# Gate and up products as seven block products a pair, with sums of blocks on GpSimd and the row norm behind down

## Chip, cores, metric

One core of one Trainium2 chip. The metric is the device time in microseconds of the whole program; single executions of it are compared by their median.

## The reference

The program is two layers of one block and two of another, on 512 tokens of width 1024, in float32. What matters here are its six feed-forwards, each behind a row norm and with a residual add:

```python
def _rms_norm(x, g):
    xf = x.astype(jnp.float32)
    y = xf * lax.rsqrt(jnp.mean(xf * xf, axis=-1, keepdims=True) + NORM_EPS)
    return y.astype(x.dtype) * g

def _swiglu(x, w_gate, w_up, w_down):
    return (jax.nn.silu(x @ w_gate) * (x @ w_up)) @ w_down
...
        x = x + 0.5 * _swiglu(_rms_norm(x, norm_ffn1[l]), ffn1_w_gate[l], ffn1_w_up[l], ffn1_w_down[l])
```

The hidden width is 2816, that is 22 tiles of 128. Four feed-forwards (two in each layer of the first kind) have this form. The two of the other layers pass the gate through a causal convolution of three taps along the tokens, with a bias, ahead of the SiLU. Between the feed-forwards stand the mixers (a recurrence, attention, a short convolution, gated linear attention, sparse attention) with their input and output projections; the change leaves their arithmetic alone.

## The kernel before

**Layout.** Activations are held with the features on the 128 partitions and the 512 tokens along the row; the residual `x_res` is eight such tiles. Every product reads its weights from memory one tile of 128 output features at a time, 1024 or 1408 input features wide.

**Three matmuls for one.** TensorE multiplies in a rounded form of float32. Each weight tile is therefore split: ScalarE copies it to a rounded high part (line 483), VectorE subtracts to get the low part, in place over the raw tile (line 534). The source is split in the same way. A chunk of 128 input features then takes three matmuls of 128x512: high by high, high by low, low by high (lines 453 to 455).

**The chain.** The function `chain` (line 338) runs a list of products in one block of five engine programs that meet only through semaphores; each engine works its list in order. The kinds are *gated* (a gate tile and an up tile in turn, 22 of each), *residual* (w_out, a_out, b_out, and down) and *projected* (w_in and the like). The sync engine's queue loads tiles into four slots; a load waits until the tile that was there has been multiplied. ScalarE and VectorE split the tiles of the next unit before they work on the output of the present one.

**A gated pair** is 2 x 8 x 3 matmuls into two banks. VectorE multiplies the gate and the up bank by the row norm `rstd` (lines 865 and 866; with taps 868 and 869, then 871, 873 and 875 for the taps), ScalarE applies SiLU (851 or 853), VectorE multiplies the two (878), ScalarE rounds the result to `hid_hi` (855) and VectorE makes `hid_lo` (880). All 22 hidden tiles are kept, split, before down begins.

**Down** takes each output tile as two weight tiles of 11 chunks and one bank of 66 matmuls. The method `add_residual` adds the bank to `x_res` (832) and makes the next product's source: times the gain (836), high part on ScalarE (824), low part (838), and the sum of squares (826, 844). The norm itself is one matmul with ones, a logarithm and an exponential; it is applied behind the next product.

**GpSimd** does nothing in feed-forwards. In the w_in products it shifts tokens (`shift_tokens`, lines 641 to 645) by tensor-tensor and tensor-scalar instructions of 128x512, beside VectorE's work on the same product. A memory product (`w_mem`) has 256 columns in place of 512 and is otherwise made the same way. The chains that begin behind a mixer take their first two tiles from loads issued in the mixer (`load_ahead`, line 1392).

**Order by hand.** The order on ScalarE and VectorE is the order of the calls in the two `body` functions of `chain`. It decides what is behind a waiting instruction.

## Time and profile before

| | us |
|---|---|
| median of 3 executions | 3426.71 |
| lowest and highest | 3426.07, 3429.78 |
| span of the profiled execution | 3422.6 |
| its own time beside that | not listed; the median is 4.1 above the span |
| TensorE busy | 3326.1 |
| VectorE busy | 1746.2 |
| ScalarE busy | 1271.6 |
| GpSimd busy | 334.0 |

The profile's span runs from the first to the last instruction of one execution. The time of an execution has a few microseconds around it. A busy time is the union of an engine's instructions. Matmuls are pipelined: each is listed with its full length, while the next one starts earlier, so the cost of one is the distance between two starts.

### The profile page before, as it was taken

Reading aid. Unit: us, or ns where it says so; the run is one execution under the profiler, and the core shown is the slowest. Engines: PE = TensorE matmul, PEld = TensorE weight load, DVE = VectorE, ACT = ScalarE, POOL = GpSimd, SP = SyncE. Lnnn points to the kernel's source line nnn. Section 1 sums busy time; section 2 is a strip of 40 time slices with the busy share of each in tenths; the row PEclk is TensorE's granted clock in tenths of the full one; section 3 lists DMA queues with packets and bytes.
Section 4 is the critical chain, followed back from the end, with each engine's and each line's share of the span. In section 5 each row is a group of like instructions: output and inputs, shape, how many; then the busy total and the mean of one; then the engine's idle time right before and its main releaser. Section 6 shows DMA issues by size and latency. Waiting matters only on the chain. (4 is left out here: it accounts for less than half of the span.)

```text
span 3422.6 us, 52494 instructions
## 1 busy us (share of the span) xinstructions
PE 3326.1 (97%) x21166; PEld 2725.5 (80%) x21166; DVE 1746.2 (51%) x2634; ACT 1271.6 (37%) x1871; POOL 334.0 (10%) x277
## 2 busy tenths in 40 slices
PE   7999999899999999999999999989999998899998
PEld 5888879788888888878878888877888876678886
DVE  4444365564443444355474443456665354766652
ACT  3222356742223222245753232335233242643221
POOL 0000224500000000051610000010000001400000
PEclk9999999999999999999999999999999999999999
DMA  3233320033332223231013332322323241023232
GB/s 112 93 97 104 110 80 10 15 102 98 93 106 91 94 96 105 92 104 38 16 62 98 94 104 97 124 68 74 98 94 108 87 138 72 14 93 97 93 109 76
DMA packets 73608, 295.76 MB, mean 86 GB/s; under 512 B 8160, under 2 KB 9056, under 8 KB 72288
## 3 DMA queue, kind: packets, MB, share of 16 engines
q1 hardware_dynamic: 73440, 293.32, 26.1%
q8 instruction: 131, 2.15, 0.3%
q14 instruction: 37, 0.30, 0.0%
HBM read 291.19 MB, written 2.10 MB: 86 GB/s over the span
## 5 line engine op out<-in xcount | busy, mean ns | idle before, releaser
L453 PE MATMUL bank<-src_hi,tile_hi 128*128 128x512 f32 x2736 | 1078.7, 394 | 6.0 <-DVE tile_lo L534 4.7
L455 PE MATMUL bank<-src_hi,tile_lo 128*128 128x512 f32 x2736 | 1065.8, 390 | 0.0
L454 PE MATMUL bank<-src_lo,tile_hi 128*128 128x512 f32 x2736 | 1065.6, 389 | 0.0
L534 DVE TENSOR_TENSOR tile_lo<-raw_tiles,tile_hi 128x1024 fp32r<-128x1024 f32 (+1 forms) x486 | 625.2, 1311 | 75.6 <-ACT tile_hi L483 59.3
L453 PEld LDWEIGHTS bank<-src_hi,tile_hi 128*128 128x128 f32 x2736 | 514.2, 188 | 126.2 <-issue 12.5
L454 PEld LDWEIGHTS bank<-src_lo,tile_hi 128*128 128x128 f32 x2736 | 514.4, 188 | 111.7 <-issue 6.7
L455 PEld LDWEIGHTS bank<-src_hi,tile_lo 128*128 128x128 f32 x2736 | 514.3, 188 | 107.9
L483 ACT ACTIVATE tile_hi<-raw_tiles 128x1024 fp32r<-128x1024 f32 (+1 forms) x486 | 526.1, 1111 | 69.1 <-DMA raw_tiles<-in_b_in 34.3
L453 PE MATMUL bank<-hid_hi,tile_hi 128*128 128x512 f32 x1312 | 510.8, 389 | 0.2
L454 PE MATMUL bank<-hid_lo,tile_hi 128*128 128x512 f32 x1312 | 510.5, 389 | 0.0
L455 PE MATMUL bank<-hid_hi,tile_lo 128*128 128x512 f32 x1312 | 510.4, 389 | 0.0
L453 PEld LDWEIGHTS bank<-hid_hi,tile_hi 128*128 128x128 f32 x1312 | 246.3, 188 | 54.3 <-DVE tile_lo L534 3.5
L455 PEld LDWEIGHTS bank<-hid_hi,tile_lo 128*128 128x128 f32 x1312 | 246.3, 188 | 51.3
L454 PEld LDWEIGHTS bank<-hid_lo,tile_hi 128*128 128x128 f32 x1312 | 246.3, 188 | 51.1
L851 ACT ACTIVATE temps<-temps 128x512 f32<-128x512 f32 x88 | 55.8, 634 | 575.9 <-DVE temps L865 575.9
L865 DVE TENSOR_TENSOR temps<-bank,temps 128x512 f32<-128x512 f32 x88 | 60.8, 691 | 406.1 <-PE bank L455 406.1
L832 DVE SCALAR_TENSOR_TENSOR x_res<-bank,x_res 128x512 f32<-128x512 f32 (+1 forms) x80 | 55.3, 691 | 402.9 <-PE bank L455 402.9
L824 ACT ACTIVATE src_hi<-temps 128x512 fp32r<-128x512 f32 (+1 forms) x72 | 45.6, 634 | 543.3 <-DVE temps L836 543.3
L569 DVE TENSOR_TENSOR big<-bank,hspace 128x512 f32<-128x512 f32 x78 | 54.0, 692 | 201.2 <-PE bank L455 183.7
L880 DVE TENSOR_TENSOR hid_lo<-temps,hid_hi 128x512 f32 (+1 forms) x132 | 91.4, 693 | 120.2 <-ACT hid_hi L855 120.2
L853 ACT ACTIVATE temps<-temps,par 128x512 f32<-128x512 f32 x44 | 31.9, 725 | 288.8 <-DVE temps L875 288.8
L855 ACT ACTIVATE hid_hi<-temps 128x512 f32 (+1 forms) x132 | 83.6, 634 | 121.8 <-DVE temps L878 121.8
(343 smaller groups left out, 3170.7 us busy)
## 6 DMA issues: line engine op xcount, KB each, us to landing
raw_tiles<-in_gu SPq DMA_DIRECT2D x264, 512.0 KB, 3.5
raw_tiles<-in_down SPq DMA_DIRECT2D x96, 704.0 KB, 4.1
raw_tiles<-in_w_in SPq DMA_DIRECT2D x46, 512.0 KB, 3.5
raw_tiles<-in_a_in SPq DMA_DIRECT2D x17, 512.0 KB, 3.5
raw_tiles<-in_w_out SPq DMA_DIRECT2D x16, 512.0 KB, 3.5
raw_tiles<-in_w_mem SPq DMA_DIRECT2D x16, 512.0 KB, 3.5
masks<-in_masks SPq DMA_DIRECT2D x4, 1948.0 KB, 8.1
raw_tiles<-in_b_in SPq DMA_DIRECT2D x9, 512.0 KB, 3.6
```

Source lines behind the costliest of these rows:

```text
L453: nc.tensor.matmul(bank, wh, hi[:, kk, 0:p.n], start=(kk == 0), stop=False)
L454: nc.tensor.matmul(bank, wh, lo[:, kk, 0:p.n], start=False, stop=False)
L455: mm = nc.tensor.matmul(bank, wl, hi[:, kk, 0:p.n], start=False, stop=last and (p.kind == "gated" or s == p.h - 1))
L483: nc.scalar.activation(self.tile_hi[:, t, 0:kc * P], self.tile_raw[:, t, 0:kc * P], ACT.Copy).then_inc(hi_ready, 1)
L534: v.tensor_tensor(self.tile_lo[:, t, 0:kc * P], self.tile_raw[:, t, 0:kc * P], self.tile_hi[:, t, 0:kc * P].bitcast(F32), ALU.subtract).th ...
L569: v.tensor_tensor(p.dst[:, p.place(i), 0:p.n], p.banks_of(banks, k)[0], self.rstd_of(p), ALU.mult).then_inc(bank_free, 1)
L824: nc.scalar.activation(chunk(self.src_hi, i), self.temps[:, 4 + k % 2, :], ACT.Copy).then_inc(own["next_hi"], 1)
L832: v.scalar_tensor_tensor(chunk(self.x, i), p.banks_of(self.banks, k)[0], float(p.factor), chunk(self.x, i), ALU.mult, ALU.add).then_inc(ow ...
L851: nc.scalar.activation(one, one, ACT.Silu).then_inc(own["activated"], 1)
L855: nc.scalar.activation(chunk(self.hid_hi, i), prod, ACT.Copy).then_inc(own["hid_hi_ready"], 1)
L865: v.tensor_tensor(gate, bank[0], rstd, ALU.mult).then_inc(own["gate_ready"], 1)
L880: v.tensor_tensor(chunk(self.hid_lo, i), prod, chunk(self.hid_hi, i).bitcast(F32), ALU.subtract).then_inc(own["hid_ready"], 1)
```

## The change

- A gate tile and an up tile come as one load of 1024 KB, ordered in blocks: gate's first four chunks, gate's last four, up's last four, up's first four. The four halves of weights, with the two halves of the tokens, make a two by two block product. It is computed with seven block products in place of eight, each of 4 chunks x 3 matmuls of 128x256.
- Four of the seven take sums or differences of weight blocks. GpSimd makes these (`add_weights`, four instructions of 128x512 a pair). The pair's other three use blocks as they are. ScalarE and VectorE split the three straight blocks in one instruction of 1536 each, and the sums in two of 1024 each.
- Three of the seven take sums of source blocks ("turned"). They are made once per source, by `pair_source`, from two tiles of it; so w_out, a_out, b_out and the down that stands ahead of a gate work their output tiles in the order 0, 4, 1, 5, 2, 6, 3, 7.
- Partial results are copied out of the banks by ScalarE (four copies of 256 a pair: `keep_carried`, `keep_first`, `keep_late`) and added by VectorE (`first_half`, `scale_gate`, `multiply_gate`). TensorE waits inside the pair: product 4 for the first copy, 5 for the second, 6 for VectorE's first read, 7 for its second.
- The feed-forward runs in two rounds: 11 hidden tiles of gate and up, down over these, then the other 11. So `x_res` is added to twice. Only the gate is scaled by the row norm; the up half's norm is applied behind down (`by_rstd`: one more instruction a tile, two rounds).
- The tile slots are three of 1024 KB in place of four; high parts have two places in place of four, so ScalarE's split of the next tile waits until the tile before the present one is multiplied. Loops of the sequencers are written out.

The diff, cut to its core; `straight` and `combined` pick a block of the tile or of the sums:

```diff
+PAIRED = [0, 4, 1, 5, 2, 6, 3, 7]
+HALF = T // 2
+QUARTER = KD // 2 * P
...
+def feed_forward(up, down, layer, factor, next_gain, taps=None, tap_bias=None):
+    half = KF // 2
+    out = []
+    for part in range(2):
+        out.append(Product("gated", (up, layer * KF + part * half, KD), half, "x", same_norm=part == 1, offset=part * half, taps=taps, tap_bias=tap_bias))
+        out.append(Product("residual", (down, layer * 2 * KD + part, half), KD, "hid", stride=2, factor=factor, by_rstd=True,
+                           next_gain=next_gain if part else None, squared=part == 1))
+    return out
...
-    SLOTS = 4
-    SLOT = 11 * P
+    SLOTS = 3
+    SLOT = 4 * QUARTER
...
-        self.tile_hi = at("tile_hi", [P, self.SLOTS, self.SLOT], self.AT_SPLIT, F32R)
+        self.tile_hi = at("tile_hi", [P, 2, 3 * QUARTER], self.AT_HI, F32R)
...
+                    def product(bank, weights, block, by, start, of=None, turned=False):
+                        for j in range(KD // 2):
+                            if i == 0:
+                                if turned:
+                                    pe.wait_ge(own["turn_ready"], p.turns + j + 1)
+                                else:
+                                    pe.wait_ge(src_ready, p.src + 2 * j + 1 + of)
+                            (wh, wl), (hi, lo) = weights(block, j), by(j)
+                            nc.tensor.matmul(bank, wh, hi, start=start and j == 0, stop=False, skip_group_check=True)
+                            nc.tensor.matmul(bank, wh, lo, start=False, stop=False, skip_group_check=True)
+                            mm = nc.tensor.matmul(bank, wl, hi, start=False, stop=(j == KD // 2 - 1), skip_group_check=True)
+                        return mm
+                    pe.wait_ge(sum_split, 2 * n + 1)
+                    product(carried, combined, 0, lambda j: source(j, 1), True, of=0).then_inc(multiplied, 1)
+                    pe.wait_ge(tile_split, u + 1)
+                    product(first_bank, straight, 0, lambda j: source(j, 0), True, of=0).then_inc(multiplied, 1)
+                    product(single[0], straight, 1, lambda j: source(4 + j, 0), True, of=1).then_inc(multiplied, 1)
+                    pe.wait_ge(kept, 4 * n + 1)
+                    product(carried, combined, 1, lambda j: source(4 + j, 1), False, of=1).then_inc(multiplied, 1)
+                    pe.wait_ge(sum_split, 2 * n + 2)
+                    pe.wait_ge(kept, 4 * n + 2)
+                    product(first_bank, combined, 2, lambda j: turn(j, 0), False, turned=True).then_inc(multiplied, 1)
+                    if i == 0 and p.normed:
+                        sum_of_squares(p)
+                    pe.wait_ge(read_out, 2 * n + 1)
+                    product(single[1], straight, 2, lambda j: turn(j, 2), True, turned=True).then_inc(multiplied, 1)
+                    pe.wait_ge(read_out, 2 * n + 2)
+                    product(first_bank, combined, 3, lambda j: turn(j, 1), False, turned=True).then_inc(unit_done, 1)
...
+                for u, (p, i) in enumerate(units):
+                    if u < last:
+                        split_hi(u + 1)
+                    if p.kind == "gated":
+                        self.keep_carried(act, own, u, p, i)
+                        if is_pair(u - 1):
+                            self.hidden_hi(act, own, *units[u - 1])
+                        self.keep_first(act, own, u, p, i)
+                    elif is_pair(u - 1):
+                        self.hidden_hi(act, own, *units[u - 1])
+                    if is_pair(u + 1):
+                        split_sums_hi(u + 1)
+                    if p.kind == "gated":
+                        self.keep_late(act, own, u, p, i)
...
+                for u, (p, i) in enumerate(units):
+                    if is_pair(u - 1):
+                        self.multiply_gate(dve, own, u - 1, *units[u - 1])
+                    if u < last:
+                        split_lo(u + 1)
+                    if is_pair(u - 1):
+                        self.hidden_lo(dve, own, *units[u - 1])
+                    if p.kind == "gated":
+                        self.first_half(dve, own, u, p, i)
+                        split_sums_lo(u + 1, 0)
+                        split_sums_lo(u + 1, 1)
+                        self.scale_gate(dve, own, u, p, i)
+                        continue
+                    split_sums_lo(u + 1, 0)
+                    if p.kind == "residual":
...
+    def add_weights(self, pool, own, landed, u, p, i):
+        g, n, R = self.nc.gpsimd, p.pairs + i, self.SLOTS
+        added_up = own["added_up"]
+        raw = lambda block: self.tile_raw[:, u % R, block * QUARTER:(block + 1) * QUARTER]
+        total = lambda block: self.sum_raw[:, n % 2, block * QUARTER:(block + 1) * QUARTER]
+        pool.wait_ge(landed, 16 * (u // R + 1))
+        if n >= 2:
+            pool.wait_ge(own["multiplied"], 6 * (n - 2) + 1)
+        g.tensor_tensor(total(0), raw(3), raw(2), ALU.add).then_inc(added_up, 1)
+        if n >= 2:
+            pool.wait_ge(own["multiplied"], 6 * (n - 2) + 5)
+        pool.wait_ge(added_up, 4 * n + 1)
+        g.tensor_tensor(total(2), total(0), raw(0), ALU.subtract).then_inc(added_up, 1)
+        pool.wait_ge(added_up, 4 * n + 2)
+        g.tensor_tensor(total(1), raw(1), total(2), ALU.subtract).then_inc(added_up, 1)
+        if n >= 2:
+            pool.wait_ge(own["unit_done"], self.unit_of_pair[n - 2] + 1)
+        g.tensor_tensor(total(3), raw(0), raw(3), ALU.subtract).then_inc(added_up, 1)
...
+    def keep_late(self, act, own, u, p, i):
+        n = p.pairs + i
+        _, carried, single = self.pair_banks(u)
+        for k, bank in enumerate((carried, single[1])):
+            act.wait_ge(own["multiplied"], 6 * n + 4 + 2 * k)
+            act.wait_ge(own["read_out"], 2 * n + 1 + k)
+            self.nc.scalar.activation(self.kept_halves(n)[0], bank, ACT.Copy).then_inc(own["kept"], 1)
...
+    def pair_source(self, dve, own, gain, k, fed, turns, between=None):
+        v, t, j = self.nc.vector, PAIRED[k], k // 2
+        early, late, raw = self.temps[:, 4, :], self.temps[:, 5, :], self.turns_raw
+        n, step = turns + j, own["turn_step"]
+        one, g = self.x[:, t, :], gain[:, t:t + 1]
+        if k % 2 == 0:
+            v.tensor_scalar(early[:, 0:HALF], one[:, 0:HALF], g, None, ALU.mult).then_inc(step, 1)
+            v.tensor_scalar(self.late_half, one[:, HALF:T], g, None, ALU.mult).then_inc(step, 1)
+            dve.wait_ge(step, 3 * n + 2)
+            v.tensor_tensor(early[:, HALF:T], self.late_half, early[:, 0:HALF], ALU.subtract).then_inc(own["next_ready"], 1)
+        else:
+            v.tensor_scalar(late, one, g, None, ALU.mult).then_inc(own["next_ready"], 1)
+            dve.wait_ge(own["next_ready"], fed + k + 1)
+            v.tensor_tensor(raw[:, 0:HALF], late[:, HALF:T], early[:, HALF:T], ALU.subtract).then_inc(step, 1)
+            v.tensor_tensor(raw[:, HALF:2 * HALF], late[:, HALF:T], self.late_half, ALU.subtract)
+        dve.wait_ge(own["next_hi"], fed + k + 1)
+        v.tensor_tensor(self.src_lo[:, t, :], self.temps[:, 4 + k % 2, :], self.src_hi[:, t, :].bitcast(F32), ALU.subtract).then_inc(own["src_ready"], 1)
+        if k % 2:
+            dve.wait_ge(step, 3 * n + 3)
+            v.tensor_tensor(raw[:, 2 * HALF:3 * HALF], late[:, 0:HALF], raw[:, 0:HALF], ALU.subtract).then_inc(own["turned"], 1)
+            if between is not None:
+                between()
+            dve.wait_ge(own["turn_hi_ready"], n + 1)
+            v.tensor_tensor(self.turn_lo[:, j, :], raw, self.turn_hi[:, j, :].bitcast(F32), ALU.subtract).then_inc(own["turn_ready"], 1)
...
+        if p.by_rstd:
+            if p.added + i:
+                dve.wait_ge(own["x_added"], p.added + i)
+            v.tensor_tensor(levelled, bank[:, :], self.temps[:, 2, :], ALU.mult).then_inc(own["bank_free"], 1)
+            dve.wait_ge(own["bank_free"], u + 1)
+            v.scalar_tensor_tensor(one, levelled, float(p.factor), one, ALU.mult, ALU.add).then_inc(own["x_added"], 1)
+        else:
+            v.scalar_tensor_tensor(one, bank[:, :], float(p.factor), one, ALU.mult, ALU.add).then_inc(own["bank_free"], 1)
...
+    def first_half(self, dve, own, u, p, i):
+        n = p.pairs + i
+        dve.wait_ge(own["multiplied"], 6 * n + 3)
+        dve.wait_ge(own["kept"], 4 * n + 2)
+        self.nc.vector.tensor_tensor(self.temps[:, n % 2, 0:HALF], self.pair_banks(u)[2][0], self.kept_halves(n)[0], ALU.add).then_inc(own["read_out"], 1)
...
+        gate, raw, taps_done = self.temps[:, n % 2, :], self.gate_room[:, n % 2, :], own["taps_done"]
+        dve.wait_ge(own["multiplied"], 6 * n + 5)
+        dve.wait_ge(own["kept"], 4 * n + 3)
+        v.tensor_tensor(gate[:, HALF:T], self.pair_banks(u)[0], self.kept_halves(n)[0], ALU.add).then_inc(own["read_out"], 1)
...
+    def multiply_gate(self, dve, own, u, p, i):
+        v, n = self.nc.vector, p.pairs + i
+        gate, prod = self.temps[:, n % 2, :], self.temps[:, 4 + n % 2, :]
+        first, early, late = self.pair_banks(u)[0], *self.kept_halves(n)
+        dve.wait_ge(own["unit_done"], u + 1)
+        dve.wait_ge(own["kept"], 4 * n + 4)
+        v.tensor_tensor(early, first, early, ALU.add).then_inc(own["up_made"], 1)
+        v.tensor_tensor(late, first, late, ALU.add).then_inc(own["bank_free"], 1)
+        dve.wait_ge(own["activated"], n + 1)
+        dve.wait_ge(own["up_made"], n + 1)
+        dve.wait_ge(own["bank_free"], u + 1)
         v.tensor_tensor(prod, prod, gate, ALU.mult).then_inc(own["prod_ready"], 1)
...
+    a, b = tiles_of(a, KD), tiles_of(b, KD)
+    return np.concatenate([a, b[:, :, QUARTER:], b[:, :, :QUARTER]], axis=2)
 
```

## Rows read from the trace of the kernel before

**Rows 1.** Page, busy time of each engine and the granted clock of TensorE.

```profile
PE 3326.1 (97%) x21166; PEld 2725.5 (80%) x21166; DVE 1746.2 (51%) x2634; ACT 1271.6 (37%) x1871; POOL 334.0 (10%) x277
...
PEclk9999999999999999999999999999999999999999
```

**Rows 2.** Windows: us, busy us (instructions) by engine, clock, DMA share, GB/s; without, with taps.

```profile
50.00:268.00 218.00, 218.00 (x964) 180.50 (x963) 100.70 (x121) 64.24 (x80) 0.00 (x0) 1.00 0.31 98
2400.00:2620.00 220.00, 220.00 (x972) 182.21 (x972) 139.99 (x181) 65.83 (x80) 0.00 (x0) 1.00 0.31 98
```

**Rows 3.** Timeline of TensorE in a gated stage: start us, length us, instruction.

```profile
99.75 0.39 PE L453 MATMUL bank<-src_hi,tile_hi 128*128 128x512 f32 x1
...
100.88 0.39 PE L455 MATMUL bank<-src_hi,tile_lo 128*128 128x512 f32 x1
```

**Rows 4.** Timeline of TensorE in the memory product.

```profile
2268.74 0.28 PE L455 MATMUL bank<-mem_hi,tile_lo 128*128 128x256 f32 x1
...
2269.94 0.28 PE L453 MATMUL bank<-mem_hi,tile_hi 128*128 128x256 f32 x1
```

**Rows 5.** Groups of VectorE in a tap stage: instruction xcount, busy us, mean ns, idle.

```profile
L534 DVE TENSOR_TENSOR tile_lo<-raw_tiles,tile_hi 128x1024 fp32r<-128x1024 f32 x38 | 44.9, 1222 | 2.5
L875 DVE SCALAR_TENSOR_TENSOR temps<-temps,par 128x512 f32<-128x512 f32 x20 | 15.0, 751 | 2.9 <-DVE temps L873 0.2
...
L878 DVE TENSOR_TENSOR temps<-temps 128x512 f32<-128x512 f32 x20 | 13.9, 693 | 19.7 <-ACT temps L853 19.7
...
L871 DVE TENSOR_SCALAR temps<-temps,par 128x512 f32<-128x512 f32 x20 | 9.5, 477 | 0.0
L534 DVE TENSOR_TENSOR tile_lo<-raw_tiles,tile_hi 128x1408 fp32r<-128x1408 f32 x2 | 3.2, 1621 | 0.5 <-ACT tile_hi L483 0.5
```

**Rows 6.** Groups of VectorE, whole span: a 256-wide read of a bank.

```profile
L569 DVE TENSOR_TENSOR big<-bank,mem_temps 128x256 f32<-128x256 f32 x16 | 6.8, 423 | 18.7 <-PE bank L455 14.5 <-ACT mem_temps L490 4.1
```

**Rows 7.** Groups of GpSimd, whole span: its tensor-tensor instructions of 512.

```profile
L641 POOL TENSOR_TENSOR ring<-big 128x512 f32<-128x512 f32 x20 | 28.7, 1437 | 17.0 <-DVE big L569 15.0 <-POOL big L636 0.3
L645 POOL TENSOR_TENSOR big<-big,ring 128x512 f32<-128x512 f32 x20 | 28.5, 1425 | 1.7
```

**Rows 8.** Timeline of GpSimd, from 412 us.

```profile
412.68 1.04 POOL L641 TENSOR_TENSOR ring<-big 128x512 f32<-128x512 f32 x1
...
415.48 1.28 POOL L645 TENSOR_TENSOR big<-big,ring 128x512 f32<-128x512 f32 x1
416.91 1.83 POOL L641 TENSOR_TENSOR ring<-big 128x512 f32<-128x512 f32 x1
```

**Rows 9.** Timeline of VectorE in the same time.

```profile
415.01 0.69 DVE L569 TENSOR_TENSOR big<-bank,hspace 128x512 f32<-128x512 f32 x1 [3.62 <-PE bank L455]
415.62 2.22 DVE L534 TENSOR_TENSOR tile_lo<-raw_tiles,tile_hi 128x1024 fp32r<-128x1024 f32 x1
```

**Rows 10.** DMA issues: count, KB each, median us to landing.

```profile
raw_tiles<-in_gu SPq DMA_DIRECT2D x264, 512.0 KB, 3.5
raw_tiles<-in_down SPq DMA_DIRECT2D x96, 704.0 KB, 4.1
...
masks<-in_masks SPq DMA_DIRECT2D x4, 1948.0 KB, 8.1
```

**Rows 11.** Groups of ScalarE, whole span.

```profile
L483 ACT ACTIVATE tile_hi<-raw_tiles 128x1024 fp32r<-128x1024 f32 x390 | 394.9, 1047 | 49.3 <-DMA raw_tiles<-in_b_in 34.3 <-DMA raw_tiles<-in_w_mem 7.0 <-DMA raw_tiles<-in_gu 3.5
L483 ACT ACTIVATE tile_hi<-raw_tiles 128x1408 fp32r<-128x1408 f32 x96 | 131.2, 1375 | 19.9 <-DMA raw_tiles<-in_down 19.3
...
L853 ACT ACTIVATE temps<-temps,par 128x512 f32<-128x512 f32 x44 | 31.9, 725 | 288.8 <-DVE temps L875 288.8
```

**Rows 12.** Timeline of VectorE in the w_out product.

```profile
702.62 1.23 DVE L534 TENSOR_TENSOR tile_lo<-raw_tiles,tile_hi 128x1024 fp32r<-128x1024 f32 x1 [0.19 <-ACT tile_hi L483]
704.67 0.69 DVE L832 SCALAR_TENSOR_TENSOR x_res<-bank,x_res 128x512 f32<-128x512 f32 x1 [0.82 <-PE bank L455]
```

**Rows 13.** Timeline of TensorE, the first matmul of the first chain.

```profile
27.64 0.50 PE L453 MATMUL bank<-src_hi,tile_hi 128*128 128x512 f32 x1 [3.04 <-DVE tile_lo L534]
```

More of the change, by code:

```diff
@@ L178, in place, with paired_next, tile @@
         return i if self.order is None else self.order[i]
-    def banks_of(self, banks, k):
-        if self.kind == "gated":
-            return [banks[self.bank + 2 * (k % 2) + s][:, 0:self.n] for s in range(2)]
-        return [banks[self.bank + k % 2][:, 0:self.n]]
+    def paired_next(self):
+        return self.kind == "residual" and self.next_gain is not None and self.next.kind == "gated"
+    def tile(self, i):
+        return PAIRED[i] if self.kind == "residual" and self.next_gain is not None and self.paired_next() else i
     def makes_beside(self, i):
@@ L343, in chain @@
         self.chains += 1
[L344 to L345 removed]
+        first = pairs = made = rstds = sets = x_set = turns = fed = added = summed_sets = tapped = 0
         beside = len(at_start)
[L347 removed]
+        if source == "x":
+            turns, fed = KD // 2, KD
         for k, p in enumerate(products):
[L349 to L352 removed]
+            p.first, p.tiles, p.pairs, p.fed, p.added, p.tapped, p.made = first, first, pairs, fed, added, tapped, made
+            p.sums = KD * summed_sets
+            p.next = None if k + 1 == len(products) else products[k + 1]
             if p.gain is not None:
@@ L361, in chain @@
             if p.kind == "residual":
-                adds += 1
+                added += KD if p.by_rstd else 0
+                summed_sets += p.squared
                 if p.next_gain is not None:
+                    fed += KD
                     sets += 1
                     x_set = sets
-            p.sums = KD * adds
-            gates += p.kind == "gated"
+                    turns += KD // 2 if p.next.kind == "gated" else 0
+            if p.kind == "gated":
+                pairs += p.m
+                tapped += 3 * p.m + 1 if p.taps is not None else 0
@@ L465, in _ @@
[L465 to L475 removed]
+                    bank = banks[u % 2][:, 0:p.n]
@@ L855, in open_gate @@
[L855 to L863 removed]
+            at = p.offset + i
@@ L2127, in build @@
         core.load_start()
-        gate, down, w_in = core.layer_products(0)
-        core.chain([gate, down, w_in], source="x", gain=p2("norm_ffn1", 0))
+        core.chain(core.layer_products(0), source="x", gain=p2("norm_ffn1", 0))
         core.first_mixers(0)
```

555 lines of the change are left out of this document (285 added, 270 removed).

## The prediction

> **What bounds the kernel now.** I read the page first: TensorE is busy 97% of the span, at nearly the full granted clock, and VectorE 51% [rows 1]. Next the windows of one gated stage of each kind: in both TensorE is busy for the whole stretch with the clock at 1.00, GpSimd does nothing, and VectorE is at 46% without taps and 64% with them [rows 2]. So the gated stages are bound by the number of matmuls and their spacing. The timeline of such a stage gives that spacing: five intervals take 1.13 us, 0.2267 us for 512 columns [rows 3]. The memory product, with the same kind of weights and half the columns, gives ten intervals in 1.20 us, 0.120 us for 256 columns [rows 4]. The durations of single matmuls overlap; only the spacing counts. The last views are on the engines that get new work: groups of VectorE and ScalarE, GpSimd's groups and where they meet VectorE, and DMA landings.
>
> **The matmuls.** There are 264 gate and up loads [rows 10], so 132 pairs. A pair is now 48 matmuls of 512 columns, 48 x 0.2267 = 10.88 us. It becomes 7 products x 4 chunks x 3 = 84 of 256 columns, 84 x 0.120 = 10.08 us. That is 0.80 us a pair and 106 us in all: the ceiling of the change. 88 pairs have no taps, 44 have. Down keeps its matmuls (eleven chunks, twice, 7.48 us each time).
>
> **What the pair costs elsewhere.** Only 10.08 us are left for it. VectorE, with steps from one instruction's start to the next, about 0.08 us under the durations: the low part of the three straight blocks is 1536 wide, by the two widths at hand (1.22 at 1024, 1.62 at 1408 [rows 5]) 1.67; the sums' low parts 2 x 1.14; product, low part of the hidden tile and gate times row norm 3 x 0.60; four 256-wide adds of a bank 4 x 0.33 (0.423 long [rows 6]). Sum 7.07 us; taps add 0.40 + 2 x 0.70 [rows 5], so 8.87. Alone, both fit.
>
> GpSimd gets four 512-wide sums a pair, and no transfer here shows its price beside a full VectorE. One alone takes 1.04 us [rows 8], the average is 1.44 [rows 7]. The reason for the difference is in the timelines: while a GpSimd sum ran from 415.48 to 416.76, a 1024-wide split of VectorE took 2.22 us instead of 1.22; the next GpSimd sum, begun at 416.91, took 1.83 [rows 8, 9]. VectorE's read of a bank at 415.01 kept its 0.69 [rows 9]. So an instruction of VectorE on two SBUF tensors and one of GpSimd go one after the other, and bank reads are free. GpSimd's second sum must have begun 0.1 to 0.2 us ahead of the split's end, so I charge 0.9 us per sum where it is in VectorE's way.
>
> The Trainium skill, "SBUF — State Buffer" (section "SBUF: two separate sides"), says of this pair that the first to start keeps the shared ports for its whole instruction and the other blocks entirely. By that rule a sum costs VectorE its whole 1.04, and the total below would be about 42 us higher (4 x 0.14 x 44 = 25 in the tap pairs, some 0.2 x 88 = 17 in the others).
>
> The rows show ends that overlap, so 0.9 stands in the forecast and the whole 1.04 is a rival.
>
> **A pair without taps**, from the read of the first bank (G) that releases the seventh product. Product 7 starts 0.47 later and ends at 1.91; VectorE sees it 0.2 later, since a matmul lasts 0.16 beyond the start of the next (0.39 less 0.227, 0.28 less 0.12 [rows 3, 4]). In that time GpSimd's second and third sum take turns with the scaling. Then two free adds; the fourth sum, which waits for the pair's end, takes 2.5 to 3.4; product to 4.0, split to 5.67, hidden low to 6.27, first half (waits for the third block product) 6.43 to 6.76, sums' low 0 to 7.9, GpSimd's first sum of the next pair to 8.8, sums' low 1 to 9.94. The first sum comes there because its tile lands at 7.4: the load is issued when a slot is free (2.2), and 1024 KB take about 5.1 us by the line through 512, 704 and 1948 KB [rows 10]. The period would be 9.94, under TensorE's 10.08. It is level with it, so I take 10.2: 88 x (10.2 - 10.88) = **-60 us**. Bounds 10.08 (-70) and 10.8 (-7): the 9.94 with 0.14 more a sum and 0.1 a turn.
>
> **A pair with taps.** Scale, tap 0, tap 1 (to 2.41), fourth sum to 3.31, tap 2 to 4.01, SiLU (0.725) to 4.8, product to 5.45. ScalarE comes to the next tile's high part only behind that SiLU: 1.48 for 1536 columns by its two widths [rows 11], to 6.23. Then split 7.93, first sum 8.83, hidden low 9.43, first half 9.76 (product 6 needs it 1.1 us sooner), second sum to 10.53 (it waits for product 5), sums' low 0 11.67, third sum 12.57, sums' low 1 13.71, and only then G. Period 13.7 against 10.88: 44 x 2.82 = **+124 us**. Without any turn-taking the same order gives 10.8 (-4 us). If every sum hides as far as the exclusion allows, the locked instructions alone are 7.55 + 4 x 0.9 = 11.2 (+14). With whole sums in the way and 0.1 us at each of four turns it is 14.6 (+164). I take 13.7 because each sum becomes ready (landing, product 5, pair's end) while VectorE has work queued.
>
> **The source for the turned blocks.** In a w_out unit of 5.44 us VectorE's split ends 0.8 us ahead of the next read of the bank, which the last tile's chain follows at 704.67 [rows 12]; with the 0.2 from above, the chain has 0.6 us of slack. Every second tile gets three more 256-wide instructions (1.0), the wait for ScalarE's turned high part (0.9) and the turned low part (0.87), less what overlaps: 1.5 us late. Three such tiles in each of four phases: +18. The eighth stands ahead of the first pair, together with its 1536-wide split and sums: about 6 us x 4 = +24. Down into the second layer's gate: 3 x 0.7 + 5 = +7. The first pair of all waits for 1024 KB, four sums and four source chunks behind them; it began at 27.64 [rows 13] and ends about 10 us later: +10. One tile slot less (three), high parts in two: the 16 memory tiles of 2.88 us are then near transfer (3.5 [rows 10]) plus split: 16 x 0.25 = +4, and +3 at w_in and a_in. Sum **+66**, bounds 20 and 110.
>
> Costed at nothing: the scaling behind down (0.6 for the bank read and 0.7 for the add a unit; VectorE needs some 6.1 of 7.48 us; with that cover gone it is 1.3 x 96 = 125 us); ScalarE's four copies (its work is about 6 us a pair, and they run between the splits); the transfers (same bytes, no other queue moved); loops written out.
>
> **Sum.** On the span of 3422.6: -60 + 124 + 66 = +130, so 3553. The execution's own time is not listed beside its span; the median is 4.1 us above it, so **3557 us** for the metric.
>
> **Rivals.**
> 1. *Faster: the sums don't stand in the way.* Place: VectorE's work between the product and G in the tap pairs. If GpSimd's sums fall into VectorE's waits and bank reads, tap pairs take 10.8 and the others 10.08: -70 - 4 + 40 = -34, so 3393 (40: the third term without the sums at the first pairs). It decides at a tap period of 10.9: below it, with the other terms as forecast, the change gains. For it: bank reads stay free [rows 9], and VectorE idles in four places of a pair. Against: two of the sums become ready while a split is running. Chance 0.23.
> 2. *Slower yet: whole sums and turns.* A sum holds VectorE for its whole 1.04, and each turn loses 0.1 us. Pairs 10.8 and 14.6: -7 + 164 + 66, and 20 for the first pairs, 3670. For it: GpSimd's mean of 1.44 [rows 7]. Against: the overlap of the ends [rows 8, 9]. Chance 0.13. The whole 1.04 is also what the Trainium skill, "SBUF — State Buffer", states; by that rule the trace agrees that one blocks the other, and not on the last 0.14.
> 3. *No difference*, the gain of the 88 pairs equal to the rest (tap period near 11). Chance 0.04.
> 4. *The change doesn't do what it says*: 256-column matmuls at more than 0.120 us because seven groups a pair each begin with a wait. At 0.1 us a group, in the 88 pairs that TensorE bounds, 88 x 7 x 0.1 = +62, 3619. Against: the present groups begin with a wait too, and TensorE has no gap in the whole stretch [rows 2]. Chance 0.05.
> 5. The forecast, 0.55, own range 3490 to 3630.
>
> A measurement of this kernel tells about 0.2% (7 us) from no change; the three runs spread over 0.1%. Slower holds 0.55 + 0.13 + 0.05 = 0.73, same 0.04, faster 0.23. The range is 3385 to 3640: it takes in most of rival 1 and leaves out its best end and most of rivals 2 and 4.
>
> **What would show it.** Matmuls 0.120 us apart inside a block product (else the ceiling is wrong). Pairs without taps 10.1 to 10.4 us apart, tap pairs 13 to 14.5. GpSimd's sums above 1.04 on average, near 1.5, and the 1024-wide splits at 2.0 to 2.2 about once a pair. TensorE waiting in the tap stages ahead of the seventh product for VectorE's read, and no wait worth naming in the others. At w_out a TensorE wait for the split at every second tile. The forecast is wrong if tap pairs come at 11 us or less, or if the GpSimd sums stay at 1.04.

## The result and the profile after

The changed kernel takes 3630.6 us (median of 4 runs, 3623.7 to 3633.4); the kernel before beside it takes 3426.4. The ratio is 1.0591 with a 95% interval of 1.0576 to 1.0606: 204 us slower. The forecast was 3557 us, slower by 130, in a range from 3385 to 3640.

The page's busy times and the granted clock, to be read against [rows 1]:

```profile
PE 3313.1 (91%) x25918; PEld 2919.6 (81%) x25918; DVE 2575.7 (71%) x3452; ACT 1652.2 (46%) x2555; POOL 1214.0 (33%) x805
PEclk8999999999999999999999999999999999999999
```

TensorE's busy time hardly changed (3313 us against 3326, now 91% of a longer span) although it has an eighth fewer columns in gate and up (84 x 256 for 48 x 512); VectorE went from 51% to 71%. The mean granted clock is 0.973, before it was 0.993.

Windows of two gated rounds, without and with taps (columns as in [rows 2], which answers to them):

```profile
786.00:880.00 94.00, 89.21 (x727) 87.69 (x728) 85.70 (x90) 53.93 (x83) 51.66 (x32) 1.00 0.25 87
2694.00:2790.00 96.00, 80.98 (x621) 78.47 (x620) 89.09 (x94) 42.08 (x65) 45.34 (x29) 0.96 0.24 85
```

TensorE no longer fills a gated stage, and VectorE is at 91% and 93% of it. The waits of TensorE name who releases it (line waited for: us, times, longest us):

```profile
PE bank L476 <- DVE temps L1033: 93.0, 62, 3.0
PE bank L450 <- DVE tile_lo L584: 38.3, 23, 7.0
PE bank L476 <- ACT temps L914: 37.5, 23, 4.8
PE bank L476 <- issue: 24.7, 6, 6.7
```

L1033 is VectorE's second read of the first bank, which releases the seventh product; L584 ahead of L450 is the split of a weight tile outside the pairs; L914 is ScalarE's first copy out of a bank, ahead of the fourth product. The groups of GpSimd (three of the four sums) and of VectorE in the gated stages, against [rows 5 to 7]:

```profile
L894 POOL TENSOR_TENSOR sum_raw<-sum_raw,raw_tiles 128x512 f32<-128x512 f32 x132 | 246.6, 1868 | 162.8 <-PE bank L478 158.2
L896 POOL TENSOR_TENSOR sum_raw<-raw_tiles,sum_raw 128x512 f32<-128x512 f32 x132 | 229.3, 1737 | 10.3
...
L899 POOL TENSOR_TENSOR sum_raw<-raw_tiles 128x512 f32<-128x512 f32 x132 | 192.7, 1460 | 77.4 <-PE bank L478 77.3
...
L591 DVE TENSOR_TENSOR sum_lo<-sum_raw,sum_hi 128x1024 fp32r<-128x1024 f32 x264 | 441.6, 1709 | 0.0
...
L1064 DVE TENSOR_TENSOR temps<-temps 128x512 f32<-128x512 f32 x132 | 150.0, 1136 | 19.4 <-ACT temps L1015 2.3
...
L1059 DVE TENSOR_TENSOR temps<-bank,temps 128x256 f32<-128x256 f32 x132 | 55.7, 422 | 61.6 <-PE bank L478 61.6
...
L1048 DVE SCALAR_TENSOR_TENSOR temps<-temps,par 128x512 f32<-128x512 f32 x44 | 49.5, 1125 | 1.6
```

Every instruction of VectorE in the gated stages whose operands are all in SBUF (on-chip memory outside the banks that TensorE writes) is longer on average than undisturbed (a low part of 1024 columns 1.71 us against 1.22, the product L1064 1.14 against 0.69, a tap 1.13 against 0.75), while the reads of a bank stay at 0.42. One pair with taps shows it one instruction at a time. GpSimd's timeline, VectorE's and TensorE's of the same stretch:

```profile
2534.73 1.98 POOL L890 TENSOR_TENSOR sum_raw<-raw_tiles 128x512 f32<-128x512 f32 x1 [5.71 <-DMA raw_tiles<-in_gu]
2536.85 2.07 POOL L894 TENSOR_TENSOR sum_raw<-sum_raw,raw_tiles 128x512 f32<-128x512 f32 x1
2539.00 1.63 POOL L896 TENSOR_TENSOR sum_raw<-raw_tiles,sum_raw 128x512 f32<-128x512 f32 x1
2540.59 1.47 POOL L899 TENSOR_TENSOR sum_raw<-raw_tiles 128x512 f32<-128x512 f32 x1
2544.80 1.26 POOL L890 TENSOR_TENSOR sum_raw<-raw_tiles 128x512 f32<-128x512 f32 x1 [2.74 <-DMA raw_tiles<-in_gu]
```

```profile
2534.34 3.44 DVE L591 TENSOR_TENSOR sum_lo<-sum_raw,sum_hi 128x1024 fp32r<-128x1024 f32 x2
2537.71 0.41 DVE L1033 TENSOR_TENSOR temps<-bank,temps 128x256 f32<-128x256 f32 x1
2538.16 1.31 DVE L1044 TENSOR_TENSOR temps<-temps 128x512 f32<-128x512 f32 x1
2539.51 1.40 DVE L1046 TENSOR_SCALAR temps<-temps,par 128x512 f32<-128x512 f32 x1
2540.94 1.67 DVE L1048 SCALAR_TENSOR_TENSOR temps<-temps,par 128x512 f32<-128x512 f32 x1
2542.64 0.75 DVE L1050 SCALAR_TENSOR_TENSOR temps<-temps,par 128x512 f32<-128x512 f32 x1
...
2544.19 0.69 DVE L1064 TENSOR_TENSOR temps<-temps 128x512 f32<-128x512 f32 x1
2545.56 2.12 DVE L584 TENSOR_TENSOR tile_lo<-raw_tiles,tile_hi 128x1536 fp32r<-128x1536 f32 x1 [0.68 <-ACT tile_hi L517]
```

```profile
2535.83 0.28 PE L477 MATMUL bank<-turn_lo,tile_hi 128*128 128x256 f32 x1
2535.95 0.28 PE L478 MATMUL bank<-turn_hi,tile_lo 128*128 128x256 f32 x1
...
2538.17 0.39 PE L476 MATMUL bank<-turn_hi,sum_hi 128*128 128x256 f32 x1 [1.59 <-DVE temps L1033]
```

Two low parts that need 2.36 us take 3.44, since the sum begun at 2534.73 gets in between. The read of a bank at 2537.71 keeps its 0.41 beside the second sum. The next three instructions on SBUF operands take 1.31, 1.40 and 1.67 us in place of 0.69, 0.48 and 0.75, each taking turns with one of the other three sums; the one behind them, L1050, begins when the last sum is over and takes its 0.75. TensorE waits 1.59 us for the read at 2537.71. Inside a product the matmuls stand 0.12 us apart, as the ceiling had it.

**By stages**, from the first and last matmul of each product, in us against before:

| stage | forecast | measured |
|---|---|---|
| gates without taps, 8 rounds (964.6 before) | -48 | +9 |
| gates with taps, 4 rounds (480.0 before) | +136 | +107 |
| the four w_out, a_out, b_out with the gap to the gate | +18 | +50 |
| down into the second layer's gate | +7 | +9 |
| before the first matmul of the first gate (27.6) | +10 | +17 |
| memory, w_in, a_in, b_in and the rest | +7 | +12 |
| sum | +130 | +204 |

(The first pairs behind w_out, 24, are counted with their rounds here.)

### The profile page after: what moved, and what is told of

The parts are those of the page before. It is cut to its first block and busy times, and to the rows that moved or that the text cites. A ratio compares the mean times of both kernels' runs of the same rounds, so it can differ in the third digit from the quotient of the medians.

```text
span 3626.1 us, 62414 instructions
## 1 busy us (share of the span) xinstructions
PE 3313.1 (91%) x25918; PEld 2919.6 (81%) x25918; DVE 2575.7 (71%) x3452; ACT 1652.2 (46%) x2555; POOL 1214.0 (33%) x805
## 5 line engine op out<-in xcount | busy, mean ns | idle before, releaser
L517 ACT ACTIVATE tile_hi<-raw_tiles 128x1536 fp32r<-128x1536 f32 (+2 forms) x354 | 459.3, 1297 | 468.0 <-PE bank L452 425.5
L584 DVE TENSOR_TENSOR tile_lo<-raw_tiles,tile_hi 128x1536 fp32r<-128x1536 f32 (+2 forms) x354 | 566.2, 1599 | 105.7 <-ACT tile_hi L517 84.6
L450 PE MATMUL bank<-hid_hi,tile_hi 128*128 128x512 f32 x1312 | 515.3, 393 | 22.7 <-DVE tile_lo L584 22.5
L591 DVE TENSOR_TENSOR sum_lo<-sum_raw,sum_hi 128x1024 fp32r<-128x1024 f32 x264 | 441.6, 1709 | 0.0
L476 PE MATMUL bank<-turn_hi,sum_hi 128*128 128x256 f32 x1056 | 313.7, 297 | 94.5 <-DVE temps L1033 93.0
L476 PE MATMUL bank<-src_hi,sum_hi 128*128 128x256 f32 x1056 | 314.7, 298 | 89.7 <-ACT temps L914 37.5
L450 PEld LDWEIGHTS bank<-hid_hi,tile_hi 128*128 128x128 f32 x1312 | 247.7, 189 | 84.1 <-issue 29.7
L477 PE MATMUL bank<-src_lo,sum_hi 128*128 128x256 f32 x1056 | 310.2, 294 | 0.0
L478 PE MATMUL bank<-src_hi,sum_lo 128*128 128x256 f32 x1056 | 309.4, 293 | 0.0
L478 PE MATMUL bank<-turn_hi,sum_lo 128*128 128x256 f32 x1056 | 304.9, 289 | 0.0
L477 PE MATMUL bank<-turn_lo,sum_hi 128*128 128x256 f32 x1056 | 304.3, 288 | 0.0
L476 PE MATMUL bank<-src_hi,tile_hi 128*128 128x256 f32 x1056 | 302.9, 287 | 0.1
```

The lines of the kernel that those rows point to most:

```text
L450: nc.tensor.matmul(bank, wh, hi[:, c, 0:p.n], start=(c == 0), stop=False)
L476: nc.tensor.matmul(bank, wh, hi, start=start and j == 0, stop=False, skip_group_check=True)
L477: nc.tensor.matmul(bank, wh, lo, start=False, stop=False, skip_group_check=True)
L478: mm = nc.tensor.matmul(bank, wl, hi, start=False, stop=(j == KD // 2 - 1), skip_group_check=True)
L517: nc.scalar.activation(self.tile_hi[:, u % 2, 0:width(u)], self.tile_raw[:, u % R, 0:width(u)], ACT.Copy).then_inc(hi_ready, 1)
L584: v.tensor_tensor(self.tile_lo[:, u % R, 0:width(u)], self.tile_raw[:, u % R, 0:width(u)], self.tile_hi[:, u % 2, 0:width(u)].bitcast(F32) ...
```

## The experiments

The theory: a sum on GpSimd and an instruction of VectorE on SBUF operands go one after the other, and that makes the pairs long. Rivals: the order of the work alone does it, or the rounds, or the turned source. All ratios are against the kernel before, measured beside each variant.

**Without the sums.** GpSimd's four instructions are left out, and with them every wait for a sum; the sums' splits read the last block twice, so the output is another one:

```diff
-                        self.add_weights(pool, own, landed[u % R], u, p, i)
+                        pass
```

> Leaves out GpSimd's four sums of every pair; the two splits of the sums read the fourth block of the tile twice in their place, so ScalarE and VectorE have the same instructions in the same order. Theory (turn-taking of GpSimd and VectorE at SBUF sets the period of a pair): tap pairs go from 13.7 to 10.8-11.0 us, pairs without taps from 10.5 to 10.1, the first pairs of a round get about 2 us shorter: 100 + 32 + 25, in all 3455 to 3485 us. Rival (the order of VectorE's and ScalarE's own work and its waits set it): tap pairs stay above 13 us, over 3580 us.

Measured: 3414.4 us, ratio 0.9965 (0.9952 to 0.9979). From one product (L1064) to the next, the ten intervals of a round without taps take 100.8 us (on the changed kernel 104.8 on average), so 10.08 each, which is TensorE's own; with taps nearly all are 10.29. This is 41 us under the low end of what was expected. The forecast's 10.8 for taps "without any turn-taking" was too high, and 216 us hang on the sums, as turns, as waits for a sum and as lowered clock together. But only 12 us are left of the ceiling of 106.

**The sums twice.** Each of the four is computed a second time into the same place:

```diff
         g.tensor_tensor(total(0), raw(3), raw(2), ALU.add).then_inc(added_up, 1)
+        pool.wait_ge(added_up, 8 * n + 1)
+        g.tensor_tensor(total(0), raw(3), raw(2), ALU.add).then_inc(added_up, 1)
```

> Every sum on GpSimd is made twice, the second time over the first; nothing else changes. GpSimd is busy a third of the span now. Theory (turn-taking): each sum more costs VectorE 1.1 to 1.3 us in every pair, +4.4 to +5.2 us a pair, 4150 to 4300 us. Rival (GpSimd works in time that VectorE doesn't need): eight sums of 1.3 us are 10.4 us, still under the period, and under 100 us more: below 3730 us.

Measured: 4146.8 us (1.2103). Taking the 528 sums away gives 216 us, 0.41 each; adding 528 costs 516 us, 0.98 each, just under the expected range. So the first ones still found some cover, the second ones hardly any. Not all of the 0.98 is turns: the mean granted clock is 0.929 here and 0.973 on the changed kernel.

**Operands in banks.** If only SBUF operands take turns, an instruction with one operand in a bank is free of them. The row norm, the taps' running sum and the opened gate move to banks 6 and 7; but for one more exponential on ScalarE for each norm, nothing else changes:

```diff
-        v.tensor_tensor(prod, prod, gate, ALU.mult).then_inc(own["prod_ready"], 1)
+        v.tensor_tensor(prod, prod, self.banks[7][:, :], ALU.mult).then_inc(own["prod_ready"], 1)
```

> The whole computation. For gated pairs the row norm, the output of the second and third tap, the tap-0 output and SiLU's output lie in two free banks in place of SBUF, so that scale, taps and product each have one operand in a bank. Theory (turn-taking only between instructions with both operands in SBUF and GpSimd): 3.0 us of VectorE's work in a tap pair and 1.2 us in one without are no longer shut out; tap pairs 11.5 to 12.7 us, others 10.1 to 10.3, in all 3540 to 3585 us. Rival (any instruction of VectorE collides, or the order sets the period): no change within 10 us, 3620 to 3640 us.

Measured: 3558.3 us (1.0389; 1.037 to 1.0408), 72 less than the changed kernel. Groups of VectorE, the product (1136 ns on the changed kernel) and tap 0:

```profile
L1067 DVE TENSOR_TENSOR temps<-temps,bank 128x512 f32<-128x512 f32 x132 | 90.9, 688 | 19.3 <-ACT bank L1017 2.2
...
L1049 DVE TENSOR_SCALAR bank<-temps,par 128x512 f32<-128x512 f32 x44 | 33.2, 754 | 1.6
```

The product has its undisturbed length again. Pairs without taps come at 10.23, with taps mostly at 11.3 to 12.7. GpSimd's work is the same here, so these 72 us are the exclusion and not GpSimd's load or a wait for its sums. The low parts stay in SBUF and stay long (1.68 us on average).

**Eight whole products in the changed kernel's frame.** Rounds, the norm behind down, three tile slots and written-out loops stay; a pair is again 48 matmuls of 512 columns, with neither sums nor turned blocks. Core of the edit:

```diff
+                    for bank, blocks in ((banks[u % 2], (0, 1)), (banks[2 + u % 2], (3, 2))):
+                        for c in range(KD):
```

> The whole computation. The two rounds, the row norm behind down, the loads of 1024 KB into three slots and the two places for high parts stay; gate and up are made as before with 16 x 3 matmuls of 512 columns a pair, without sums, turned source or copies out of banks. Theory (all that is lost lies in the seven products and what feeds them): 3425 to 3445 us. Rival (rounds, norm and slots cost something by themselves): over 3460 us.

Measured: 3450.0 us (1.0071; 1.0051 to 1.0091), slightly above what was expected. Pairs come at 10.88. So 25 us of the 204 have nothing to do with seven products. Some 6 of them are at b_in (56.7 us against 50.7; 57.6 on the changed kernel). SyncE's timeline there, first of before and then of the changed kernel, whose stage begins at 2935.3 instead of 2805.8:

```profile
2822.35 11.21 SPq L403 DMA_DIRECT2D raw_tiles<-in_b_in  x3
```

```profile
2957.34 11.21 SPq L406 DMA_DIRECT2D raw_tiles<-in_b_in  x3
```

The last three tiles, which stand in the queue behind the loads for the next stage, are issued 22 us into the stage instead of 16.5. That they wait for the third slot is read from this, not tried.

**Without taps.** Only `taps` is left out of the feed-forwards of layers 2 and 3.

> Leaves out the three taps of layers 2 and 3 (a gate without its convolution); everything else is the changed kernel. If what makes the tap pairs long is only the VectorE time of the three taps and GpSimd's turns between them, these 44 pairs fall from 13.7 us to the 10.5 of the other pairs, first pairs of a round to 14.6: 586.6 us of the four rounds become about 484, and the total about 3525 (3515 to 3540). A rival, that the layers with taps are slow for where they stand (their tiles' landings, the clock after the mixers), keeps them near 13 us and the total above 3600.

Measured: 3518.7 us (1.0274). The four rounds take 479.8 us instead of 586.6, the others stay. It is the taps' work, not their place.

**Without turned blocks.** Products 5 to 7 read plain halves of the source:

```diff
-                    turn = lambda j, k: (half(self.turn_hi[:, j, :], k), half(self.turn_lo[:, j, :], k))
+                    turn = lambda j, k: source(j, k % 2)
```

> Leaves the turned blocks of the source out: products 5 to 7 of a pair read plain halves, so the output is another one; the matmuls, the sums on GpSimd and the gate's assembly stay. The source's theory: the 12.6 us more at each of the four w_out stages, the 8.6 us between down and gate in layer 2, and part of the first pair of the rounds behind them and of the start (17 us) are the VectorE and ScalarE instructions of the turned blocks. Then w_out with its gap falls to about 44 us as before, and the total to 3560 to 3580 (50 to 70 below the changed kernel). Rival: that time belongs to the first pair's sums, whose GpSimd instructions take turns with VectorE at that place; then w_out stays near 50 us and the total above 3600.

Measured: 3579.7 us (1.0452), 51 less. w_out takes 43.5 us (50.9 on the changed kernel, 43.4 before), but the gap behind it stays 5.8 us (0.3 before); the start is 8 us earlier. So of the 12.6 us at each w_out, 7 are turned blocks, and most of the rest lies where the first pair's sums and splits are made.

**Without both.**

> Leaves out both GpSimd's sums and the turned blocks: the seven products with all that assembles them and with the rounds, but none of the work that prepares sums. If the 3414 us without sums are 10.08 us a pair (106 us less than before) and about 96 us of sources, first pairs and rounds, of which the variant with eight products shows 25 for the rounds, then the turned blocks hold some 60 to 70: 3345 to 3360 here. Rival: the first pair's 84 matmuls wait for the sums' splits on ScalarE and VectorE or for the norm, not for turned blocks; then it stays at 3390 or above.

Measured: 3373.2 us (0.9847; 0.9829 to 0.9865), 13 to 28 us above what was expected. w_out 43.4 with a gap of 1.8. This is the floor of seven products in this frame: half of the ceiling, before any sum or turned block is made. The other half goes to the frame (25) and to the first pair of each feed-forward: its first round takes 114.9 to 118.3 us (123.7 at the start), its second 110.8 to 112.0.

**The sums on VectorE.** The four sums move from GpSimd to VectorE, and VectorE's order in a pair changes with them:

```diff
-        g, n, R = self.nc.gpsimd, p.pairs + i, self.SLOTS
+        g, n, R = self.nc.vector, p.pairs + i, self.SLOTS
```

> The four sums of a pair go to VectorE (GpSimd does nothing in the products), with VectorE's order in a pair as: product, sums, first half, low parts, second half and norm, hidden low, sums' low of blocks 2 and 3. By the turn theory a sum on VectorE costs its own 0.69 us instead of the 1.2 that a sum on GpSimd cost VectorE. VectorE's instructions of a pair without sums last 7.9 us by their means in the variant without sums; with four sums 10.7, so the other pairs take 10.7 (slower by 0.2 than on the changed kernel, where bank reads run beside a sum), the tap pairs 12.7 (2.0 of tap instructions more) instead of 13.7; total 3590 (3570 to 3615). If instead sums on GpSimd are work taken off VectorE, as long as it is not the longest engine, this kernel is slower than the changed one: above 3640.

Measured: 3506.4 us (1.0236; 1.0219 to 1.0253), 64 us under the low end of what was expected and 124 less than the changed kernel, though VectorE got 132 x 4 instructions more. Groups of VectorE, one sum and the product:

```profile
L897 DVE TENSOR_TENSOR sum_raw<-sum_raw,raw_tiles 128x512 f32<-128x512 f32 x132 | 91.4, 693 | 13.1
L1067 DVE TENSOR_TENSOR temps<-temps 128x512 f32<-128x512 f32 x132 | 91.4, 692 | 17.9 <-DVE temps L1063 0.5
```

Pairs come at 10.15 without taps and at 12.25 with them. The expected 10.7 and 12.7 were sums of durations; the starts lie about 0.08 closer, as the prediction's own sums had it, and I left that out.

**The order alone**, with the sums on GpSimd, as a control:

```diff
-                    if u < last:
-                        split_lo(u + 1)
-                    if is_pair(u - 1):
-                        self.hidden_lo(dve, own, *units[u - 1])
                     if p.kind == "gated":
                         self.first_half(dve, own, u, p, i)
+                    if u < last:
+                        split_lo(u + 1)
```

> Control for the variant with the sums on VectorE, which also changed the order of VectorE's instructions in a pair: here the order alone is changed, and the sums stay on GpSimd. If the 124 us between that variant (3506) and the changed kernel (3631) come from where the sums run, the order gives little: tap pairs stay above 13 us, others near 10.5, total 3600 to 3645. If the order was what gained, tap pairs come to about 12.3, the others to 10.2, first pairs of a round lose their 4 us, and the total falls to 3510 to 3530.

Measured: 3710.9 us (1.0843), slower than either theory had it. In this order the long split stands ahead of the read of L1033, and TensorE waits 138 us for it in place of 93; the rest of the 80 us was not traced. So the order by itself is not the gain; with it, moving the sums from GpSimd to VectorE is worth 204 us.

**Seven and eight.** From the sums on VectorE: eight whole products in the layers with taps and for the first pair of each feed-forward, and no turned blocks for the layers with taps.

```diff
+    def whole(self, i):
+        return self.kind == "gated" and (self.taps is not None or (i == 0 and not self.same_norm))
```

> Computes everything. The variant with the sums on VectorE, with eight whole products (as in the variant with eight) for all pairs of the layers with taps and for the first pair of a feed-forward, so that no first pair waits for sums or turned blocks and no turned blocks are made for the layers with taps. From the stages of the variants measured so far: 78 pairs at 10.15 us in rounds of about 112 and 113 where before has 120; w_out with its gap 50 instead of 43.7 at the two layers without taps behind it, 45.1 and 121.8 (44.0 and 120.5 before) at the two with taps; the start 35 instead of 27.6; b_in 7 longer. In sum about 3410 us (3395 to 3430), ratio 0.996. If the gain of VectorE's sums needs the first pair's slack, or what is left of the turned blocks still delays the second pair, the rounds stay at 118 and the total is 3430 or more.

Measured: 3416.3 us (0.9977; 0.9968 to 0.9986). Against what was expected of it, it does not compute everything: in the paired source the late half of the first four chunks is stored as a difference, so the late half of those first pairs is another one. Its time holds for that only.

**The same, complete**, with 24 matmuls more in each such pair, and the turned blocks' last two instructions behind the next tile's split:

```diff
+                                if p.taps is None and c < KD // 2:
+                                    (early_hi, early_lo), late = source(c, 0), bank[:, HALF:T]
+                                    nc.tensor.matmul(late, wh, early_hi, start=False, stop=False, skip_group_check=True)
...
                     if u < last:
                         split_lo(u + 1)
+                    self.finish_turn_lo(dve, own)
```

> Computes everything. Two edits on the variant before it. First, that one multiplied the late half of the first pair with the difference of the halves instead of the late half; here 24 matmuls of 256 columns in each of the four first pairs without taps put that right: at 120 ns each 2.9 us, 11.5 in all. Second, VectorE's and ScalarE's last instruction of a turned block wait behind the split of the next tile instead of standing before it, where the trace shows TensorE waiting 1.1 to 1.3 us at every second w_out tile for that split. If this wait is what w_out's 48.2 us are longer by, w_out goes to about 43.5 and down before layer 2's gate from 61.6 to 60: 16 us less. In sum 3416 + 11.5 - 16 = 3412 (3406 to 3422), faster than before by 0.35%. If VectorE's total work sets the w_out tiles, the stages stay at 48 and the total is 3428, the time of before.

Measured: 3423.7 us, ratio 0.9989 (0.998 to 0.9998), just above the expected range. w_out comes to 44.1 us and down before the second layer's gate to 59.6, so the split that stood late was what made them long; but only two w_out stages have turned blocks here, not the three I counted, and first pairs cost the 2.9 us each. It is level with before by the bound of 0.2%. No variant that computes everything beats the kernel before by more than a measurement can tell.

## Why the prediction was right or wrong

**Right: the mechanism and the sign.** The turn-taking read from [rows 8, 9] is what decides. The runs confirm each part: free reads of a bank (0.42 us throughout), locked SBUF instructions (banks), cost per sum (none, twice, on VectorE). The size was less well met: 3630.6 us is 74 above the 3557 of the sum and just above the forecast's own 3490 to 3630; it lies in the stated range by 9 us.

**The ceiling** held: 0.120 us in a product, 10.08 us a pair where nothing disturbs. Rival 4 is out.

**Tap pairs** were forecast at 13.7. Eight of the ten intervals of a round, from product to product, lie at 12.9 to 14.5, on average 13.7. The last two, where no next sums come, are 10.3 and 9.4, and these I did not set apart: +107 instead of +136.

**Pairs without taps are the step that failed**, "the period would be 9.94 ... I take 10.2", 88 x -0.68 = -60. These rounds came out at +9 where -48 was forecast, 57 us more. The ten intervals take 104.8 us on average, 10.48 each: 80 x 0.28 = 22 us. The larger part, the other 35, is the first pair of each round, which I priced behind w_out alone. In a second round VectorE begins the first pair's product (L1064) 15.4 us after the round's first matmul, without sums 11.2. The cause is in the timelines of GpSimd, VectorE and TensorE at the start of the first layer's second round:

```profile
239.34 2.27 POOL L899 TENSOR_TENSOR sum_raw<-raw_tiles 128x512 f32<-128x512 f32 x1
243.27 1.36 POOL L890 TENSOR_TENSOR sum_raw<-raw_tiles 128x512 f32<-128x512 f32 x1 [1.65 <-DMA raw_tiles<-in_gu]
244.78 2.06 POOL L894 TENSOR_TENSOR sum_raw<-sum_raw,raw_tiles 128x512 f32<-128x512 f32 x1
246.91 2.13 POOL L896 TENSOR_TENSOR sum_raw<-raw_tiles,sum_raw 128x512 f32<-128x512 f32 x1
```

```profile
241.72 1.76 DVE L584 TENSOR_TENSOR tile_lo<-raw_tiles,tile_hi 128x1536 fp32r<-128x1536 f32 x1 [1.26 <-POOL sum_raw L899]
243.40 0.42 DVE L1025 TENSOR_TENSOR temps<-bank,temps 128x256 f32<-128x256 f32 x1
243.73 4.18 DVE L591 TENSOR_TENSOR sum_lo<-sum_raw,sum_hi 128x1024 fp32r<-128x1024 f32 x2
247.84 0.41 DVE L1033 TENSOR_TENSOR temps<-bank,temps 128x256 f32<-128x256 f32 x1
```

```profile
248.31 0.58 PE L476 MATMUL bank<-turn_hi,sum_hi 128*128 128x256 f32 x1 [2.75 <-DVE temps L1033]
248.68 0.42 PE L477 MATMUL bank<-turn_lo,sum_hi 128*128 128x256 f32 x1
248.90 0.41 PE L478 MATMUL bank<-turn_hi,sum_lo 128*128 128x256 f32 x1
```

The second pair's sums fall into the end of down and the start of the first pair, and VectorE's split waits 1.26 us for the last of them, at 241.6. Then the third pair's tile has landed, and its sums, from 243.27 on, stretch the second pair's two low parts from 2.36 to 4.18 us. TensorE waits 2.75.

**A cost that stood in no term: the clock.** After that wait the matmuls stand 0.21 apart, not 0.12. The window of that microsecond:

```profile
248.30:249.30 1.00, 0.99 (x4) 1.00 (x5) 0.95 (x1) 0.38 (x1) 0.75 (x1) 0.50 0.00 0
```

The granted clock is 0.50, the lower level of 1.2 GHz; it fell at 247.8, in the wait, and is back at 1.00 at 251.2. Not every wait does this: behind the one of 1.59 us that ends at 2538.17 it stays at 1.00. Over the gated rounds 572 steps between matmuls are of this length; at 0.21 less 0.12 that is 54 us of TensorE's time. Without the sums there are 152 of them, 14 us. 382 of the 572 are in the tap rounds, where VectorE sets the period and part of it is hidden, which no run tries; so 54 is an upper bound of what the clock costs. The forecast let every wait cost its own length.

**w_out** was forecast at 18 and the start at 10. I priced VectorE's extra instructions as lateness of three tiles a phase, 1.5 us each. The trace of the changed kernel has it at the first such tile:

```profile
726.82 0.96 DVE L960 TENSOR_TENSOR turn_lo<-temps,turn_hi 128x768 fp32r<-128x768 f32 x1 [0.91 <-ACT turn_hi L934]
727.70 0.69 DVE L1008 TENSOR_TENSOR temps<-temps 128x512 f32<-128x512 f32 x1
728.30 1.22 DVE L584 TENSOR_TENSOR tile_lo<-raw_tiles,tile_hi 128x1024 fp32r<-128x1024 f32 x1
```

The wait for ScalarE and the turned low part stand ahead of the split that TensorE needs. That was in the forecast; its size was 7 a phase and not 4.5, and 5 us more for the first pair stand in the gap, not in the round where I had put them. **b_in** (+7) had no term.

**Rival 1** falls: the sums do stand in the way. The kernel without sums comes near its 3393 with 3414, but partly by luck: its tap pairs take 10.29 where the rival had 10.8, and by the same sum what is outside the pairs costs some 84 us in place of its 40. **Rival 2** (whole sums and turns, 3670) was nearer for the single sum. The sum at 2544.80 above begins in the last 0.1 us of the product, and the split begun at 2545.56 is the one that waits; it takes 1.26 us, not 1.04. The two low parts of 1.22 us begun at 2534.34 would take 2.36 alone (starts 0.08 under the durations); they took 3.44, so the sum between them held VectorE for 1.08 us, not for my 0.9. By the rule of the Trainium skill, "SBUF — State Buffer" (section "SBUF: two separate sides"), the one that starts first keeps the ports for its whole instruction; the trace agrees but for 0.18 us at the ends. That the tap pairs still came out at 13.7 and not above would fit a sum that costs more and finds more cover than I gave it, two errors against each other; this is argued, and part of the good agreement is luck.

## What to carry to other kernels

Before work is moved to GpSimd to spare VectorE, look at where VectorE's operands are in that stretch: here only its instructions with an operand or a result in a bank ran undisturbed. Beside SBUF-to-SBUF work a sum of 512 columns cost 0.4 to 1.0 us of the span on GpSimd and 0.69 us of VectorE where VectorE did it itself, and moving the sums back, with VectorE's order fitted to it, gained 124 us. A saving in matmuls must be set against the first unit of every stage, where all that prepares it comes at once, and against the clock: a wait of 2.75 us here was followed by 2.9 us at half speed. And before trusting a ceiling, build the variant without the extra work: here the one without the sums was worth 12 us of 106.

## What the hardware showed that was not expected

- A 512-column sum on GpSimd took 1.26 to 1.28 us at its shortest in all four places, where the shortest of before took 1.04 [rows 8]. Why is open.
- GpSimd gets its turn even between two queued instructions of VectorE (2534.34: two of 1.22 in 3.44), and VectorE between two of GpSimd; neither is kept out for long.
- One operand in a bank, or a result in one, frees an instruction from the turns, also when the others are in SBUF: with the gate in a bank the product takes 0.688 us on average, and tap 0, with only its result in one, 0.754. But that tap 0 costs 0.477 undisturbed in SBUF [rows 5].
